# Late column groups of a layer norm: sums added on VectorE instead of summed one by one on TensorE

## The chip, the cores and the metric
The kernel runs on one core of a Trainium2 chip. The metric is the time of one execution in microseconds (us), the median over runs. The core's engines are TensorE (PE in the rows; PEld is its weight load), VectorE (DVE), ScalarE (ACT), GpSimd (POOL) and SyncE (SP), which runs the queue of weight transfers.

## The reference
Two layers of an encoder work on 544 tokens (512 of a prompt, 32 of a second request) of 1024 features. Each layer has four blocks, and each ends in a layer norm over the features:

```python
def layer_norm(x, g, b):
    xf = x.astype(jnp.float32)
    mu = jnp.mean(xf, -1, keepdims=True)
    var = jnp.mean(jnp.square(xf - mu), -1, keepdims=True)
    return ((xf - mu) * lax.rsqrt(var + EPS) * g + b).astype(x.dtype)
...
    x = layer_norm(ALPHA * x + 0.5 * swiglu(x, lw['w_ffn1_in'], lw['w_ffn1_out']), g[0], b[0])
    x = layer_norm(ALPHA * x + mix, g[1], b[1])
    x = layer_norm(ALPHA * x + memory_attend(x, mem_k, mem_v, lw['mem_w_q'], lw['mem_w_o']), g[2], b[2])
    x = layer_norm(ALPHA * x + 0.5 * swiglu(x, lw['w_ffn2_in'], lw['w_ffn2_out']), g[3], b[3])
```

So there are eight norms. Everything is float32 to the outside.

## The kernel before
Features lie on the 128 partitions in eight groups (KC = 8), tokens along the free axis (T = 544) in two halves of 272 columns (TH). The residual stream is `Y`. A float32 product is made of three fast passes: each operand is split into a rounded high part and the rest (`XH`, `XL` for the stream, `WH`, `WL` for a weight chunk), and TensorE does XH by WH, XL by WH and XH by WL. Weight chunks of 512 KB come through five slots `WR` from SyncE's queue; ScalarE copies a chunk to `WH`, GpSimd subtracts to make `WL` (L358), each in its own order of chunks.

A norm needs, for each token, the sum of y and of y squared over all 1024 features. For the first groups VectorE adds y to `YS` and the square (made by ScalarE in `SQ`) to `QS` (`residual`), under the matmuls of the block. The last one or two groups (`SPLIT`: group 7 in the norms behind the two FFNs, groups 6 and 7 behind the token mixer "wo" and the cross-attention "co") are late: their first half of tokens is finished before the second. This makes three norms of the first kind that are followed by matmuls, one that ends the kernel, and four of the second kind. TensorE sums over partitions with a matmul of plain float32 against a matrix of ones (`CST`). `norm_sums` does YS and QS of both halves, then `norm_last(.., 0)` adds the late groups of the first half, and `norm_last(.., 1)` those of the second half. The second comes inside `quad`, the first matmuls of the next block: TensorE works there on the first half of tokens chunk by chunk, as the normalized x arrives (`x_ready`): three weight tiles for each of the chunks 0 to 3, then `norm_last(.., 1)`, then the fourth tile's chunks 0 to 3 and all four tiles for chunks 4 to 7, and only then the second half of tokens.

VectorE's order in `layer_norm` is the hand-written loop over g: `mul` of chunk g, `sub` of chunk g+2, `lo` of chunk g-1 (which makes XL and counts `x_ready` up); at g = 2 it puts in `residual_last(1)`, at g = 5 `head(1)`, which reads the sums and makes mean and variance of the second half. ScalarE's order is: chunks 0 to 2 of XH and Y, `square_last` of the second half, chunk 3, then the copy of one weight chunk (`hi_to(c0 + 3)`), which lets GpSimd start on the same chunk, then chunks 4 to 7. YS, QS, SQ, MEAN and RSTD are parts of the tile `LNT`, so rows name them LNT.

Of the kernel before, what the change touches and what calls it, by code (L numbers as in the profile page):

```python
# [23 lines left out]
ALU = mybir.AluOpType  # L24
# [7 lines left out]
TH = T // 2  # L32
# [44 lines left out]
SPLIT = [(7,), (6, 7), (6, 7), (7,)]  # L77
# [38 lines left out]
def build(nc, io):  # L116
    with ExitStack() as ctx:
# [7 lines left out]
        def sem(name):  # L125
            return ctx.enter_context(nc.semaphore(name))
# [16 lines left out]
        IDENT, ONES, BLK, SEL = (CST[:, i * 128:(i + 1) * 128] for i in range(4))  # L143
# [8 lines left out]
        YS, QS, MEAN, RSTD = LNT[0], LNT[1], LNT[2], LNT[3]  # L152
        SQ = LNT[4:6]
# [94 lines left out]
        PS = ctx.enter_context(nc.psum_tensor("PS", [128, 8, 512], F32))  # L248
# [7 lines left out]
        def hs(h):  # L256
            return slice(h * TH, (h + 1) * TH)

        def ch(c, h):
            return slice(c * T + h * TH, c * T + (h + 1) * TH)  # L260
# [5 lines left out]
        w_used = [sem(f"w_used{s}") for s in range(SLOTS)]  # L266
        bank_free = [sem(f"bank_free{b}") for b in range(4)]
        names = ("const_in small_in x_in0 x_in1 x_in2 x_in3 x_hi x_ready x_done mem_in mem_hi mem_ready mem_st "
                 "group_end h_ready y_upd y_sq q_add stats_ready half_mm y_last sq_last st_s st_q st_rd var rstd ln_d y_fin "
                 "hist_in caches_in gla_in pooled pool_mm pool_hi pool_lo kr_ready krp_ok krot_mm "  # L270
                 "rq_sq rq_mm rq_v rq_r ck_in latr_hi lat_ready tanh_r gq_ok z_in z_mm z_abs z_l B_ok eb_ok kdE kd_sub kd_ok "
                 "kdt_mm kdt_ok ds_mm ds_rd sb_ok lv_e lv_x lv_E lv_mm lv_sel o_mm o_ok o_sq o_ms o_v o_r o_y o_hi o_lo "
# [4 lines left out]
        S = {n: sem(n) for n in names}  # L277

        def settle(eng):

            eng.sem_inc(S["waited"], 1)
# [5 lines left out]
        def chunk_done(l, j):  # L287

            s, n = chunk_at(l, j)
            return w_used[s], n + 2  # L290
# [12 lines left out]
        def pair(name, m):  # L303

            if name != "co":
                return m % 2, m // 2
            return CO_PAIR[m], CO_PAIR[:m].count(CO_PAIR[m])

        def split(l, i, h, g):

            return 2 * (l * SPLITS[4] + SPLITS[i]) + h * len(SPLIT[i]) + g + 1
# [51 lines left out]
        def _(pe):  # L363
# [3 lines left out]
            def mm(out, lhsT, rhs, start, stop):  # L367
                return pe.matmul(out, lhsT, rhs, start=start, stop=stop, skip_group_check=True)  # L368
# [120 lines left out]
            def norm_sums(n):  # L489

                pe.wait_ge(S["stats_ready"], n + 1)
                for h in (0, 1):
                    mm(PS[:, 4 + h, 0:TH], ONES, YS[:, hs(h)], True, False)
                    mm(PS[:, 6 + h, 0:TH], ONES, QS[:, hs(h)], True, False)

            def norm_last(l, i, h):

                for g, m in enumerate(SPLIT[i]):
                    pe.wait_ge(S["y_last"], split(l, i, h, g))
                    r = mm(PS[:, 4 + h, 0:TH], ONES, Yf[:, ch(m, h)], False, m == KC - 1)  # L500
                r.then_inc(S["st_s"], 1)
                for g, m in enumerate(SPLIT[i]):
                    pe.wait_ge(S["sq_last"], split(l, i, h, g))
                    r = mm(PS[:, 6 + h, 0:TH], ONES, SQ[m % 2][:, hs(h)], False, m == KC - 1)
                r.then_inc(S["st_q"], 1)
# [35 lines left out]
            def proj_rest(l, name, n, H, Lo, start):  # L541
                for m in range(start, KC - 2):
                    b, use = pair(name, m)
                    pe.wait_ge(*freed(l, b, name, use))
                    gemm(l, CBASE[name] + m, chunk_tiles(2 * b, H, Lo))
                parts = [(CBASE[name] + m, chunk_tiles(2 * pair(name, m)[0], H, Lo)) for m in SPLIT[n_of[name]]]
                for m, (j, tiles) in zip(SPLIT[n_of[name]], parts):
                    b, use = pair(name, m)
                    pe.wait_ge(*freed(l, b, name, use))
                    part(l, j, of(0, tiles), S["half_mm"])  # L550
                norm_sums(n)
                second_half(l, n_of[name], parts)
# [7 lines left out]
            for l in range(L):  # L560
# [20 lines left out]
                for h in (0, 1):  # L581
                    m = mm(PS[:, 4 + h, 0:TH], SMALL[0:16, SM_WA:SM_WA + 128], GA[0:16, hs(h)], True, True)
# [3 lines left out]
                for h in (0, 1):  # L586
                    m = mm(PS[:, 6 + h, 0:TH], SEL[64:128, :], GA[64:128, hs(h)], True, True)
# [16 lines left out]
                for c in (0, 1):  # L604
                    for h in (0, 1):
                        m = mm(PS[:, 4 + 2 * c + h, 0:TH], SMALL[:, SM_PW + c * 128:SM_PW + (c + 1) * 128], UP[:, ch(c, h)],
                               True, True)
# [255 lines left out]
                for i in range(5):  # L863
                    n = 128 if i < 4 else NS
                    heads = []
                    for h in range(4):
                        g, e = divmod(h, 2)
# [10 lines left out]
                    for h, out in heads:  # L878
                        a = A[:, h * NP_ + i * 128:h * NP_ + (i + 1) * 128] if i < 4 else AS[0:NS, h * NS:(h + 1) * NS]
                        m = mm(out, VT[0:n, i * 256 + h * 64:i * 256 + (h + 1) * 64], a, i == 0, True)  # L880
# [4 lines left out]
                for g in (0, 1):  # L885
                    for h in (0, 1):
                        m = mm(PS[:, 4 + 2 * g + h, 0:TH], BLK, LN_[:, g * T + h * TH:g * T + (h + 1) * TH], True, True)
# [25 lines left out]
                for i in range(4):  # L913
                    u = i % 2
                    pe.wait_ge(*freed(l, u, "memv", i // 2))
                    for s in (0, 1):
# [11 lines left out]
                        for kk in range(4):  # L928
                            w = WL[w_][:, kk * 256:(kk + 1) * 256]
                            for t in (0, 1):  # L930
                                o = (4 * s + kk) * NMEM + t * 128
                                out = PS[:, 2 * u, t * 256:(t + 1) * 256]
                                m = mm(out, MMH[:, o:o + 128], w, False, 4 * s + kk == 7)
# [552 lines left out]
        def _(ve):  # L1486
            def tt(out, a, b, op):
                return ve.tensor_tensor(out, a, b, op)  # L1488

            def stt(out, a, sc, b, op0, op1):  # L1490
                return ve.scalar_tensor_tensor(out, a, sc, b, op0, op1)  # L1491
# [17 lines left out]
            def layer_norm(l, i, scale, j0, j1):  # L1509


                n = 4 * l + i
                last = n == 4 * L - 1
                first = l * SPLITS[4] + SPLITS[i]

                def residual_last(h):
                    for g, m in enumerate(SPLIT[i]):
                        if h == 0:
                            ve.wait_ge(S["half_mm"], first + g + 1)
                        else:  # L1520
                            ve.wait_ge(*chunk_done(l, j0 + m if len(SPLIT[i]) == 2 else j0 + 21))
                        settle(ve)
                        y = Yf[:, ch(m, h)]
                        stt(y, PS[:, 2 * pair(NAME[i], m)[0] + h, 0:TH], scale, y, ALU.mult, ALU.add).then_inc(S["y_last"], 1)

                def head(h):
                    ve.wait_ge(S["st_s"], 2 * n + h + 1)
                    settle(ve)
                    ve.tensor_scalar(MEAN[:, hs(h)], PS[:, 4 + h, 0:TH], 1.0 / D, None, ALU.mult)  # L1529
                    ve.drain()  # L1530
                    tt(YS[:, hs(h)], MEAN[:, hs(h)], MEAN[:, hs(h)], ALU.mult)
                    ve.wait_ge(S["st_q"], 2 * n + h + 1)
                    settle(ve)
                    ve.drain()
                    stt(RSTD[:, hs(h)], PS[:, 6 + h, 0:TH], 1.0 / D, YS[:, hs(h)], ALU.mult,
                        ALU.subtract).then_inc(S["st_rd"], 1)
                    ve.drain()
                    ve.tensor_scalar(RSTD[:, hs(h)], RSTD[:, hs(h)], 0.0, EPS / ALPHA ** 2, ALU.max, ALU.add).then_inc(S["var"], 1)

                def sub(h, c):  # L1540
                    y = Yf[:, ch(c, h)]
                    tt(y, y, MEAN[:, hs(h)], ALU.subtract)

                def mul(h, c):
                    y = Yf[:, ch(c, h)]
                    tt(y, y, RSTD[:, hs(h)], ALU.mult).then_inc(S["ln_d"], 1)

                def lo(h, c):
                    ve.wait_ge(S["y_fin"], 16 * n + 8 * h + c + 1)
                    settle(ve)  # L1550
                    tt(XL[:, ch(c, h)], Yf[:, ch(c, h)], XH[:, ch(c, h)].bitcast(F32), ALU.subtract).then_inc(S["x_ready"], 1)

                ve.drain().then_inc(S["stats_ready"], 1)
                residual_last(0)
                head(0)

                steps = [(h, c) for h in (0, 1) for c in range(KC)]
                for g in (0, 1):
                    sub(*steps[g])
                for g, (h, c) in enumerate(steps):  # L1560
                    if c == 0:
                        ve.wait_ge(S["rstd"], 2 * n + h + 1)
                        settle(ve)
                    ve.drain()  # L1564
                    mul(h, c)
                    if g + 2 < 2 * KC:
                        sub(*steps[g + 2])
                    if g and not last:
                        lo(*steps[g - 1])
                    if g == 2:  # L1570
                        residual_last(1)
                    if g == 5:
                        head(1)
                if not last:
                    lo(1, KC - 1)
# [20 lines left out]
            for l in range(L):  # L1596
# [435 lines left out]
                for i in range(4):  # L2032
# [3 lines left out]
                    for t in (0, 1):  # L2036
                        o = i * 256 + t * D
                        j = ve.tensor_copy(MV[0][:, o:o + 256], PS[:, 2 * u, t * 256:(t + 1) * 256])
# [241 lines left out]
```

## Time and profile before

| | |
|---|---|
| median of 3 runs | 2901.59 us (2900.22 to 2901.95) |
| the profiled execution | 2903.03 us, its span 2901.3 us |
| TensorE busy | 2853.6 us, 98% of the span |
| VectorE, ScalarE, GpSimd busy | 1029.8, 928.0, 1076.6 us |
| TensorE's clock, mean over the span | 0.997 of full |

The span is what the profiler saw of the engines' work; the execution's time has 1.7 us more around it. A row of a timeline gives start, duration, engine, line, operation and tiles; in square brackets stands the idle time before it and what ended it.

### The profile page before, as it was taken

The page shows a single profiled execution, that of the slowest core. Times are in us where ns is not written, and L with a number is a line of the kernel's source. Part 1 is how long each engine was busy: PE and PEld are TensorE (multiplying, and loading weights), DVE is VectorE, ACT ScalarE, POOL GpSimd, SP SyncE. Part 2 cuts the span into 40 slices and gives each one's busy share as a digit, 9 for nine tenths or more (in the row PEclk, how much of TensorE's full clock was granted, in tenths as well). Part 3 has the DMA queues.
Part 4 walks back from the last instruction along what each step waited for, and adds up shares of the span by engine and source line. Part 5 has one row for each costly group of instructions (what it writes and reads, how often), then busy time and mean ns, then how long its engine had stood idle before and what let it go on. Part 6 is the DMA issues. An engine that isn't in the chain of part 4 may idle for free.

```text
span 2901.3 us, 53776 instructions
## 1 busy us (share of the span) xinstructions
PE 2853.6 (98%) x22522; PEld 2758.1 (95%) x22522; DVE 1029.8 (35%) x1893; ACT 928.0 (32%) x1412; POOL 1076.6 (37%) x451
## 2 busy tenths in 40 slices
PE   8999999999999999999999999999999999999997
PEld 8999999699999899999999999987999998999997
DVE  3111145644435551111241111466435364511113
ACT  3222244522335352222242222444223353522222
POOL 3333324134362333333343333241343622333441
PEclk9999999999999999999999999999999999999999
DMA  4222222122262122222222222221223511222222
GB/s 155 87 87 87 88 66 92 44 87 84 95 209 68 52 81 87 87 87 88 84 88 87 87 87 88 83 85 35 89 89 96 203 66 52 81 87 87 87 88 68
DMA packets 75705, 257.08 MB, mean 89 GB/s; under 512 B 10704, under 2 KB 15696, under 8 KB 74256
## 3 DMA queue, kind: packets, MB, share of 16 engines
q1 hardware_dynamic: 67376, 239.55, 25.9%
q10 hardware_dynamic: 8160, 15.05, 1.5%
q8 instruction: 133, 2.18, 0.3%
q14 instruction: 36, 0.29, 0.0%
HBM read 246.70 MB, written 7.87 MB: 88 GB/s over the span
## 4 chain that ended last, share of the span: by engine, by line
PE 91%; DVE 4%; DVEq 2%; issue 2%; ACT 1%; DMA 1%; ACTq 0%; POOL 0%; SPq 0%; PEldq 0%; POOLq 0%
PE PS L368 90%; DMA WR<-in_w 1%; DVEq L1564 1%; DVE Y L1488 1%; PE PS L690 1%; ACT LNT L1043 0%; DVE P L1819 0%; DVE O L1491 0%; DVE XL L1488 0%; DVEq L1530 0%; ACTq L1295 0%; DVE LNT L1491 0%; ACT P L1043 0%; DVE LNT L1529 0%; POOL WL L358 0%
## 5 line engine op out<-in xcount | busy, mean ns | idle before, releaser
L358 POOL TENSOR_TENSOR WL<-WR,WH 128x1024 fp32r<-128x1024 f32 x445 | 1071.6, 2415 | 1768.2 <-ACT WH L1043 1768.2
L368 PE MATMUL PS<-XH,WH 128*128 128x272 f32 x4192 | 918.2, 290 | 18.3 <-DVE WL L1488 12.4
L368 PE MATMUL PS<-XL,WH 128*128 128x272 f32 x4192 | 909.5, 288 | 0.0
L368 PEld LDWEIGHTS PS<-XH,WH 128*128 128x128 f32 x4192 | 673.9, 188 | 28.5 <-issue 14.9
L1043 ACT ACTIVATE WH<-WR 128x1024 fp32r<-128x1024 f32 x450 | 474.0, 1056 | 698.9 <-DMA WR<-in_w 688.2
L368 PEld LDWEIGHTS PS<-XL,WH 128*128 128x128 f32 x4192 | 674.7, 189 | 0.3
L368 PE MATMUL PS<-XH,WL 128*128 128x272 f32 x4192 | 643.6, 288 | 0.0
L368 PEld LDWEIGHTS PS<-XH,WL 128*128 128x128 f32 x4192 | 572.3, 188 | 0.0
L1488 DVE TENSOR_TENSOR LNT<-LNT,PS 128x544 f32<-128x544 f32 x88 | 63.4, 721 | 789.8 <-PE PS L368 749.3
L1043 ACT ACTIVATE LNT<-PS 128x544 f32<-128x544 f32 (+4 forms) x174 | 102.0, 596 | 728.0 <-PE PS L368 700.4
L368 PE MATMUL PS<-HL,WH 128*128 128x272 f32 x1408 | 299.0, 289 | 0.0
L368 PE MATMUL PS<-HH,WH 128*128 128x272 f32 x1408 | 298.8, 288 | 0.0
L368 PEld LDWEIGHTS PS<-HH,WH 128*128 128x128 f32 x1408 | 225.9, 189 | 0.3
L368 PEld LDWEIGHTS PS<-HL,WH 128*128 128x128 f32 x1408 | 224.5, 188 | 0.3
L1491 DVE SCALAR_TENSOR_TENSOR Y<-PS,Y 128x544 f32<-128x544 f32 (+1 forms) x76 | 47.8, 633 | 444.5 <-PE PS L368 444.5
L368 PE MATMUL PS<-HH,WL 128*128 128x272 f32 x1408 | 197.3, 288 | 0.0
L368 PEld LDWEIGHTS PS<-HH,WL 128*128 128x128 f32 x1408 | 184.6, 188 | 0.0
L1488 DVE TENSOR_TENSOR Y<-Y,LNT 128x272 f32<-128x272 f32 x256 | 117.5, 498 | 14.4 <-ACT LNT L1043 3.7
L1043 ACT ACTIVATE LNT<-LNT 128x272 f32<-128x272 f32 (+3 forms) x64 | 36.6, 572 | 205.7 <-DVEq L1912 116.2
L1488 DVE TENSOR_TENSOR LNT<-LNT 128x544 f32<-128x544 f32 (+3 forms) x76 | 81.0, 1066 | 27.6 <-ACT LNT L1043 25.5
L1043 ACT ACTIVATE Y<-Y,SMALL 128x272 f32<-128x272 f32 x128 | 76.9, 602 | 3.6 <-DVE Y L1488 3.5
L1488 DVE TENSOR_TENSOR HL<-LNT,HH 128x544 f32 (+1 forms) x88 | 72.0, 818 | 12.3 <-issue 0.3
(241 smaller groups left out, 2864.6 us busy)
## 6 DMA issues: line engine op xcount, KB each, us to landing
WR<-in_w SPq DMA_DIRECT2D x450, 512.0 KB, 3.5
Y<-in_x ACTq DMA_DIRECT2D x4, 544.0 KB, 8.5
MRAW<-in_mem ACTq DMA_DIRECT2D x2, 1024.0 KB, 4.9
MKs<-in_memk_in ACTq DMA_DIRECT2D x2, 1024.0 KB, 6.1
MVs<-in_memv_in ACTq DMA_DIRECT2D x2, 1024.0 KB, 9.8
out_mem_k<-MKp ACTq DMA_DIRECT2D x2, 1024.0 KB, 6.4
out_mem_v<-MVp ACTq DMA_DIRECT2D x2, 1024.0 KB, 9.1
out_y<-Y SPq DMA_DIRECT2D x3, 544.0 KB, 3.0
```

The costliest lines, as they stand in the source:

```text
L358: pool.tensor_tensor(WL[s][:, :], WR[s][:, :], WH[s][:, :].bitcast(F32), ALU.subtract).then_inc(lo_ready[s], 1)
L368: return pe.matmul(out, lhsT, rhs, start=start, stop=stop, skip_group_check=True)
L690: pe.transpose(PS[:, 3 * e + bank, o + (i - kb) * 128:o + (i - kb + 1) * 128], p[:, po:po + 128], IDENT)
L1043: return act.activation(out, in_, func, **kw)
L1488: return ve.tensor_tensor(out, a, b, op)
L1491: return ve.scalar_tensor_tensor(out, a, sc, b, op0, op1)
L1564: ve.drain()
```

## The change
For the second half of tokens, VectorE now adds each late group to YS right behind its residual step, and its square to QS in a new step `squares_last` at g = 3. TensorE leaves the second half out of `norm_sums`, and in `norm_last(.., 1)` does one matmul for YS and one for QS in place of one per late group and kind. The first half is treated as before.

```diff
             def norm_sums(n):
 
                 pe.wait_ge(S["stats_ready"], n + 1)
-                for h in (0, 1):
-                    mm(PS[:, 4 + h, 0:TH], ONES, YS[:, hs(h)], True, False)
-                    mm(PS[:, 6 + h, 0:TH], ONES, QS[:, hs(h)], True, False)
+                mm(PS[:, 4, 0:TH], ONES, YS[:, hs(0)], True, False)
+                mm(PS[:, 6, 0:TH], ONES, QS[:, hs(0)], True, False)
 
             def norm_last(l, i, h):
 
+                if h:
+                    pe.wait_ge(S["ys_last"], 4 * l + i + 1)
+                    mm(PS[:, 5, 0:TH], ONES, YS[:, hs(1)], True, True).then_inc(S["st_s"], 1)
+                    pe.wait_ge(S["qs_last"], 4 * l + i + 1)
+                    mm(PS[:, 7, 0:TH], ONES, QS[:, hs(1)], True, True).then_inc(S["st_q"], 1)
+                    return
                 for g, m in enumerate(SPLIT[i]):
...
                         stt(y, PS[:, 2 * pair(NAME[i], m)[0] + h, 0:TH], scale, y, ALU.mult, ALU.add).then_inc(S["y_last"], 1)
+                        if h:
+                            ve.drain()
+                            j = tt(YS[:, hs(1)], YS[:, hs(1)], y, ALU.add)
+                    if h:
+                        j.then_inc(S["ys_last"], 1)
+
+                def squares_last():
+                    for g, m in enumerate(SPLIT[i]):
+                        ve.wait_ge(S["sq_last"], split(l, i, 1, g))
+                        settle(ve)
+                        ve.drain()
+                        j = tt(QS[:, hs(1)], QS[:, hs(1)], SQ[m % 2][:, hs(1)], ALU.add)
+                    j.then_inc(S["qs_last"], 1)
...
                     if g == 2:
                         residual_last(1)
+                    if g == 3:
+                        squares_last()
```

On VectorE, in the norm behind "wo" of the first layer, the program has these rows before, from the `lo` of chunk 1 to the first step of `head(1)` (Y<-PS,Y is the late residual step, XL<-Y,XH is a `lo`):

```order
443 L1488 TENSOR_TENSOR XL<-Y,XH 128x272
444 L1491 SCALAR_TENSOR_TENSOR Y<-PS,Y 128x272 x2
445 L1488 TENSOR_TENSOR Y<-Y,LNT 128x272 x2
446 L1488 TENSOR_TENSOR XL<-Y,XH 128x272
447 L1488 TENSOR_TENSOR Y<-Y,LNT 128x272 x2
448 L1488 TENSOR_TENSOR XL<-Y,XH 128x272
449 L1488 TENSOR_TENSOR Y<-Y,LNT 128x272 x2
450 L1488 TENSOR_TENSOR XL<-Y,XH 128x272
451 L1529 TENSOR_SCALAR LNT<-PS 128x272
```

And of the changed kernel, at the same place on VectorE:

```order
445 L1493 TENSOR_TENSOR XL<-Y,XH 128x272
446 L1496 SCALAR_TENSOR_TENSOR Y<-PS,Y 128x272
447 L1493 TENSOR_TENSOR LNT<-LNT,Y 128x272
448 L1496 SCALAR_TENSOR_TENSOR Y<-PS,Y 128x272
449 L1493 TENSOR_TENSOR LNT<-LNT,Y 128x272
450 L1493 TENSOR_TENSOR Y<-Y,LNT 128x272 x2
451 L1493 TENSOR_TENSOR XL<-Y,XH 128x272
452 L1493 TENSOR_TENSOR LNT<-LNT 128x272 x2
453 L1493 TENSOR_TENSOR Y<-Y,LNT 128x272 x2
454 L1493 TENSOR_TENSOR XL<-Y,XH 128x272
455 L1493 TENSOR_TENSOR Y<-Y,LNT 128x272 x2
456 L1493 TENSOR_TENSOR XL<-Y,XH 128x272
```

Two adds stand ahead of the `lo` of chunk 2 and four ahead of that of chunk 3; behind an FFN it is one and two. On TensorE, at `norm_sums` behind the first FFN (HH and HL are its operand), the difference is:

```order
 L368 MATMUL PS<-HH,WL 128x272 x8
-L368 MATMUL PS<-LNT,CST 128x272 x4
+L368 MATMUL PS<-LNT,CST 128x272 x2
 L368 MATMUL PS<-HH,WH_66 128x272
```

Two of the four matmuls with ones are gone there, in all eight norms.

## Rows read from the trace of the kernel before
**Rows 1.** The page: busy time of the engines, and the chain by engine.
```profile
PE 2853.6 (98%) x22522; PEld 2758.1 (95%) x22522; DVE 1029.8 (35%) x1893; ACT 928.0 (32%) x1412; POOL 1076.6 (37%) x451
...
PE 91%; DVE 4%; DVEq 2%; issue 2%; ACT 1%; DMA 1%; ACTq 0%; POOL 0%; SPq 0%; PEldq 0%; POOLq 0%
```
**Rows 2.** Tile CST: matmuls with ones, min/median/max ns, two records each.
```profile
L368 PE MATMUL PS<-LNT,CST x160: 392/392/397, 406.2 to 2886.9; 128*128 128x272 f32 x160
...
L368 PE MATMUL PS<-Y,CST x48: 390/391/497, 408.8 to 2886.4; 128*128 128x272 f32 x48
```
**Rows 3.** Timeline of TensorE at `norm_sums` behind the first FFN.
```profile
405.18 1.18 PE L368 MATMUL PS<-HH,WL 128*128 128x272 f32 x8
406.19 2.00 PE L368 MATMUL PS<-LNT,CST 128*128 128x272 f32 x8
407.83 0.49 PE L368 MATMUL PS<-HH,WH 128*128 128x272 f32 x1
408.16 0.29 PE L368 MATMUL PS<-HL,WH 128*128 128x272 f32 x1
```
**Rows 4.** Timeline of VectorE in the norm behind "wo", first layer.
```profile
902.04 0.78 DVE L1491 SCALAR_TENSOR_TENSOR Y<-PS,Y 128x272 f32<-128x272 f32 x2
902.91 0.79 DVE L1488 TENSOR_TENSOR Y<-Y,LNT 128x272 f32<-128x272 f32 x2
...
904.15 0.79 DVE L1488 TENSOR_TENSOR Y<-Y,LNT 128x272 f32<-128x272 f32 x2
904.86 0.43 DVE L1488 TENSOR_TENSOR XL<-Y,XH 128x272 fp32r<-128x272 f32 x1
905.38 2.97 DVE L1488 TENSOR_TENSOR Y<-Y,LNT 128x272 f32<-128x272 f32 x2
908.28 0.43 DVE L1488 TENSOR_TENSOR XL<-Y,XH 128x272 fp32r<-128x272 f32 x1
908.63 0.43 DVE L1529 TENSOR_SCALAR LNT<-PS 128x272 f32<-128x272 f32 x1
```
**Rows 5.** Timeline of ScalarE, same norm.
```profile
903.39 0.61 ACT L1043 ACTIVATE XH<-Y,SMALL 128x272 fp32r<-128x272 f32 x1
...
904.41 1.05 ACT L1043 ACTIVATE WH<-WR 128x1024 fp32r<-128x1024 f32 x1
```
**Rows 6.** Timeline of GpSimd, same norm.
```profile
905.54 2.52 POOL L358 TENSOR_TENSOR WL<-WR,WH 128x1024 fp32r<-128x1024 f32 x1 [12.34 <-ACT WH L1043]
```
**Rows 7.** Timeline of TensorE, same norm.
```profile
904.11 0.39 PE L368 MATMUL PS<-XH,WH 128*128 128x272 f32 x1 [0.17 <-DVE XL L1488]
...
905.35 0.39 PE L368 MATMUL PS<-XH,WH 128*128 128x272 f32 x1
...
906.57 1.08 PE L368 MATMUL PS<-Y,CST 128*128 128x272 f32 x4
...
911.78 0.40 PE L368 MATMUL PS<-XH,WH 128*128 128x272 f32 x1 [0.21 <-DVE XL L1488]
```
**Rows 8.** Timeline of VectorE in the norm behind the first FFN, first layer.
```profile
416.47 0.79 DVE L1488 TENSOR_TENSOR Y<-Y,LNT 128x272 f32<-128x272 f32 x2
...
418.42 0.43 DVE L1488 TENSOR_TENSOR XL<-Y,XH 128x272 fp32r<-128x272 f32 x1
418.95 2.98 DVE L1488 TENSOR_TENSOR Y<-Y,LNT 128x272 f32<-128x272 f32 x2
```
**Rows 9.** Timelines of GpSimd and of TensorE, that norm.
```profile
419.10 2.53 POOL L358 TENSOR_TENSOR WL<-WR,WH 128x1024 fp32r<-128x1024 f32 x1 [11.47 <-ACT WH L1043]
...
425.35 0.39 PE L368 MATMUL PS<-XH,WH 128*128 128x272 f32 x1 [0.75 <-DVE XL L1488]
```
**Rows 10.** Stretches in the first attention: busy us, then PEclk, DMA share, GB/s.
```profile
562.90:564.90 2.00, 0.00 (x0) 0.01 (x1) 1.90 (x7) 0.60 (x2) 0.00 (x0) 1.00 0.00 0
565.40:568.70 3.30, 3.30 (x9) 1.53 (x8) 0.92 (x6) 1.02 (x4) 0.00 (x0) 0.50 0.00 0
```
**Rows 11.** Timeline of TensorE at the end of that gap.
```profile
564.92 0.80 PE L368 MATMUL PS<-LNT 128*128 128x512 f32 x1 [2.03 <-DVE BL L1488]
```
**Rows 12.** Timeline of VectorE in the last norm, second layer's last FFN.
```profile
2885.57 0.44 DVE L1491 SCALAR_TENSOR_TENSOR Y<-PS,Y 128x272 f32<-128x272 f32 x1 [0.15 <-PE PS L368]
```

More of the change, by code:

```diff
@@ L268, in build @@
         names = ("const_in small_in x_in0 x_in1 x_in2 x_in3 x_hi x_ready x_done mem_in mem_hi mem_ready mem_st "
-                 "group_end h_ready y_upd y_sq q_add stats_ready half_mm y_last sq_last st_s st_q st_rd var rstd ln_d y_fin "
+                 "group_end h_ready y_upd y_sq q_add stats_ready half_mm y_last sq_last ys_last qs_last st_s st_q st_rd var rstd ln_d y_fin "
                  "hist_in caches_in gla_in pooled pool_mm pool_hi pool_lo kr_ready krp_ok krot_mm "
```

## The prediction
> **What bounds the kernel.** The page comes first: TensorE is busy 98% of the span and makes 91% of the chain that ended last [rows 1]. So a matmul that goes away is worth its time, as long as TensorE doesn't wait at that place anyway. Then the tile of the ones matrix, for what the change removes [rows 2], and then the timelines of the four engines around the late groups of one norm, since TensorE's two waits there are for VectorE's `lo` steps [rows 7]. The reader is to see that in the first half of `quad` TensorE follows VectorE: its third chunk waits (904.11, 0.17 idle), its fourth starts at 905.35, 0.06 behind the end of the `lo` of 904.86 (+0.43) [rows 4, 7], and the sixth waits again (911.78). I work the norms with two late groups (four of them, behind "wo" and "co") on this one, since each repeats it.
>
> **What TensorE saves.** Eight records of plain float32 stand for the four matmuls of `norm_sums`. The eight fast ones ahead took 1.01 us to the next start, 0.126 each; the next pair after the sums starts at 408.16, so its first really began at 408.03: 1.84 us for four, 0.46 each [rows 3]. The late groups of the second half are 1, 2, 2, 1 a layer. Each norm loses two matmuls in `norm_sums`; `norm_last` of the second half goes from two per late group to two, so loses two more where two groups are late and none behind the FFNs. In all 8 x 2 + 4 x 2 = 24, that is 11.0 us. The 0.92 us out of `norm_sums` lie ahead of both engines: TensorE's `norm_last(.., 0)` comes earlier, with it the mean and everything VectorE does in the first half. I give all eight norms this 0.92 and work the rest in the old trace's clock, taking 0.92 off at the end.
>
> **What VectorE adds, two late groups.** A step behind a drain starts 0.52 after the one ahead (904.86 to 905.38), one that needs none 0.35 (0.79 for two, 0.44 of it the second) [rows 4]. The late residual part took 0.87 (902.04 to 902.91). Now it is step, drain, add, step, drain, add, drain: 0.52 + 0.35 + 0.52 + 0.52 = 1.91, so +1.04. `squares_last` has two adds, each behind a drain: +1.04 again. So the `mul` of chunk 3 moves from 902.91 to 903.95, that of chunk 4 from 904.15 to 906.23, and the `lo` of chunk 3 from 904.86 to 906.94. The squares themselves are no wait: they are done on ScalarE ahead of 904.
>
> **Where it lands.** ScalarE's chunk 3 waits for that `mul`, so XH moves from 903.39 to 904.43 and the weight copy behind it from 904.41 to 905.45 [rows 5]; GpSimd's subtraction, which starts as the copy ends, from 905.54 to 906.58 [rows 6]. Before, it came 0.68 us behind the start of the `lo` of chunk 3. There it hit the pair of 905.38, which took 2.97 us where two such steps take 0.79, and ended at 908.35, 0.29 behind the end of GpSimd's step (908.06) [rows 4, 6]. That hold was cheap, because TensorE had the sums and the fourth tile to do. Now GpSimd starts 0.36 us ahead of the `lo` of chunk 3, and the `lo` is held. GpSimd's step takes 2.37 without its own wait of 0.15, so it ends between 908.95 and 909.3, by whether it first lets the `sub` ahead of it finish; either way the `lo` starts at about 909.2 (0.22 behind, as at 908.28) and ends at 909.6. TensorE starts chunk 3 at 909.66, not 905.35. It is idle from 906.28 (chunk 2 started at 905.15, nine matmuls) for 3.4 us.
>
> The Trainium skill (SBUF — State Buffer, "Who interferes with whom") says that VectorE with both inputs in SBUF and GpSimd share a port pair under an exclusive lock, where the first to start holds it for its whole instruction. By that rule the order of these two starts decides, and the trace agrees (2.97 us against 0.79).
>
> From there TensorE has nine matmuls, two sums and 24 matmuls to the sixth chunk: 33 x 0.126 + 0.92 = 5.07 us. VectorE's side for the same chunk: the first sum is out at 909.66 + 1.13 + 0.7 (0.23 between its two passes, 0.39 the second [rows 2], 0.1 to be seen) = 911.5, and `head(1)` to the sixth chunk took 3.15 (908.63 to 911.78): 914.65, the same. So the sixth chunk starts at 914.73, less 0.92 is 913.81 against 911.78: **+2.03 us** a norm. Behind it TensorE is the slower of the two, so nothing is given back. Four norms: **+8.1 us**.
>
> **One late group, three norms.** The `lo` of chunk 3 moves by 2 x 0.52 from 418.42 to 419.46, GpSimd's step by 0.52 from 419.10 to 419.62 [rows 8, 9]. Here the `lo` is still first, by 0.16 us; GpSimd waits for it (0.31) and ends at 422.14 in place of 421.63; the held steps are now `mul` and `sub` in place of `sub` alone (0.35 more). So +0.86 behind it, less 0.92: **-0.06** each, -0.2 for three. Were GpSimd first, the same sum as above gives 421.43 + 5.07 = 426.5 against 425.35 [rows 9], +1.15 each: the upper end of this term is +3.4.
>
> **The last norm** has no GpSimd step and no matmul behind it, VectorE works to the end from 2885.57 on [rows 12]: +1.04 - 0.92 = **+0.1**. The sum so far is 8.1 - 0.2 + 0.1 = +8.0 us.
>
> **The clock.** The longest gap between matmuls in the body before is 2.03 us [rows 11], it comes twice (once a layer), and behind each the granted clock is 0.50 for 3.3 us, that is 1.2 GHz, where it was 1.00 ahead and in the gap [rows 10]. The new gap is 3.4 us and no other norm of before has one. In a stretch at half clock TensorE does half its work, 1.7 us lost; below nothing can't be, above it could be twice, with two stretches on end. I take one full stretch a gap: 4 x 1.7 = **+6.8**. Since TensorE is what limits behind the gap, nothing hides it.
>
> The Trainium skill (TensorE: Matmul & The Clock Gate, Part 1, "HAM oscillation — how this bites in real kernels") warns that each idle wait which is long enough makes the next work start cold. The two stretches of the trace agree; without that rule the sum stays at +8.0 us.
>
> Sum: 8.0 + 6.8 = +14.8. The profiled execution would go from 2903.03 to 2917.8 (span 2901.3 to 2916.1), the median, 1.4 below it, from 2901.59 to **2916.4 us**.
>
> **Rivals.** *The clock stays* at 1.00 in these gaps, as they stand among dense matmuls and not in a loose attention stage: +8.0, 2909.6 us. Chance 0.20. *The `lo` escapes:* if GpSimd starts 0.4 us later than I have it, or VectorE is let in ahead of it, then the `lo` of chunk 3 ends at 907.37 and TensorE's chunk 3 starts at 907.43; the sixth chunk follows VectorE (`head` from about 910.2, +3.15), 912.4 after the 0.92, that is +0.6 a norm, about 2904 us, which the measurement can hardly tell from no change. Chance 0.13. *The saving stays:* VectorE's adds are covered and TensorE's 24 matmuls come off whole, 2890.6 us; it decides if TensorE reached the third and fourth chunks later than VectorE by 2.1 us, and the rows have it waiting there instead [rows 7]. Chance 0.05. *Worse:* GpSimd is first behind the FFNs too (+3.4), or the clock is low for more than one stretch: 2920 or more. Chance 0.12. My forecast has 0.50.
>
> **Range and chances.** From the escape to the worse case: 2906 to 2921 leaves out the two cheap cases and little of the dear one. A measurement here tells about 0.2%, 5.8 us. Faster is the saving that stays, 0.05. Within 0.2% is the escape and a little of the rest, 0.15. Slower is all else, 0.80.
>
> **What would show it.** In the profile after: eight records less at the ones of each norm behind "wo" and "co", four behind an FFN; in the four norms the XL of chunk 3 (or the `sub` and it) stretched to GpSimd's end, and a row of TensorE with 3 us idle before it, released by VectorE's XL; behind the FFNs the XL of chunk 3 not stretched; mean clock under 0.997, with stretches at 0.50 behind these gaps. I am wrong if the pair held by GpSimd is still the one behind the `lo` of chunk 3, or if no new low stretch is seen.

## The result and the profile after

| | before | changed |
|---|---|---|
| median of 4 runs | 2901.77 us (2900.22 to 2902.76) | 2918.10 us (2915.65 to 2919.37) |
| profiled execution, its span | 2903.03, 2901.3 us | 2919.37, 2917.6 us |
| mean clock of TensorE | 0.997 | 0.992 |

The change makes the kernel slower: the ratio is 1.0056, 95% interval 1.0044 to 1.0068. The forecast was 2916.4 us.

The page of the changed kernel, engines and chain, against [rows 1]: TensorE has 48 instructions less and is busy 1.6 us less, at a span 16.3 us longer.

```profile
PE 2852.0 (98%) x22474; PEld 2757.4 (95%) x22474; DVE 1038.9 (36%) x1917; ACT 930.0 (32%) x1412; POOL 1078.6 (37%) x451
...
PE 91%; DVE 4%; DVEq 2%; issue 1%; ACT 1%; DMA 1%; ACTq 0%; SPq 0%; PEldq 0%
```

The matmuls with ones, against [rows 2]: 24 records less in each of the two groups, which are the 24 matmuls (two records each).

```profile
L368 PE MATMUL PS<-LNT,CST x136: 390/392/661, 406.6 to 2903.6; 128*128 128x272 f32 x136
...
L368 PE MATMUL PS<-Y,CST x24: 390/391/393, 408.3 to 2894.6; 128*128 128x272 f32 x24
```

And at `norm_sums` behind the first FFN four records in place of the eight of [rows 3]:

```profile
406.62 1.08 PE L368 MATMUL PS<-LNT,CST 128*128 128x272 f32 x4
```

Now the norm behind "wo" of the first layer. VectorE, against [rows 4]. The adds are the rows that write LNT; `lo` of chunk 3 is the XL at 908.07.

```profile
900.94 0.43 DVE L1496 SCALAR_TENSOR_TENSOR Y<-PS,Y 128x272 f32<-128x272 f32 x1
901.46 0.44 DVE L1493 TENSOR_TENSOR LNT<-LNT,Y 128x272 f32<-128x272 f32 x1
901.82 0.43 DVE L1496 SCALAR_TENSOR_TENSOR Y<-PS,Y 128x272 f32<-128x272 f32 x1
902.35 0.44 DVE L1493 TENSOR_TENSOR LNT<-LNT,Y 128x272 f32<-128x272 f32 x1
902.88 0.79 DVE L1493 TENSOR_TENSOR Y<-Y,LNT 128x272 f32<-128x272 f32 x2
903.59 0.43 DVE L1493 TENSOR_TENSOR XL<-Y,XH 128x272 fp32r<-128x272 f32 x1
904.12 0.96 DVE L1493 TENSOR_TENSOR LNT<-LNT 128x272 f32<-128x272 f32 x2
905.17 2.98 DVE L1493 TENSOR_TENSOR Y<-Y,LNT 128x272 f32<-128x272 f32 x2
908.07 0.43 DVE L1493 TENSOR_TENSOR XL<-Y,XH 128x272 fp32r<-128x272 f32 x1
...
912.02 0.44 DVE L1547 TENSOR_SCALAR LNT<-PS 128x272 f32<-128x272 f32 x1 [2.29 <-PE PS L368]
```

ScalarE's copy and GpSimd's step there, against [rows 5, 6]:

```profile
904.38 1.04 ACT L1048 ACTIVATE WH<-WR 128x1024 fp32r<-128x1024 f32 x1
...
905.50 2.34 POOL L358 TENSOR_TENSOR WL<-WR,WH 128x1024 fp32r<-128x1024 f32 x1 [12.61 <-ACT WH L1048]
```

TensorE, against [rows 7]: its third and its fourth chunk of the first half.

```profile
904.08 0.39 PE L368 MATMUL PS<-XH,WH 128*128 128x272 f32 x1 [1.25 <-DVE XL L1493]
908.55 0.60 PE L368 MATMUL PS<-XH,WH 128*128 128x272 f32 x1 [3.07 <-DVE XL L1493]
...
910.76 2.02 PE L368 MATMUL PS<-LNT,CST 128*128 128x272 f32 x4
```

The row of 2.98 us holds a `mul` and a `sub`, and it stands one group earlier than the row of 2.97 us in [rows 4]: ahead of the `lo` of chunk 3, not behind it. TensorE's fourth chunk starts 16.91 us behind `norm_sums` (891.64) where it was 13.52 (891.83 to 905.35), 3.39 later; the forecast was 4.31 - 0.92 = 3.39. The two sums, 2.02 us for four records where four took 1.08, show the clock. Stretches of that norm and, last, of the whole low stretch of its counterpart in the second layer (columns as in [rows 10]):

```profile
905.50:907.60 2.10, 0.00 (x0) 0.00 (x0) 2.10 (x2) 1.12 (x2) 2.10 (x1) 1.00 0.00 0
907.70:908.50 0.80, 0.00 (x0) 0.00 (x0) 0.80 (x2) 0.00 (x0) 0.15 (x1) 0.50 0.00 0
908.60:914.50 5.90, 5.90 (x22) 5.44 (x23) 3.28 (x9) 1.63 (x4) 0.00 (x0) 0.50 0.00 0
914.60:918.00 3.40, 3.40 (x29) 3.40 (x29) 3.12 (x9) 3.26 (x7) 0.00 (x0) 1.00 0.00 0
...
2351.60:2358.30 6.70, 4.28 (x15) 3.82 (x16) 4.25 (x7) 1.75 (x4) 1.72 (x1) 0.50 0.00 0
```

The clock falls to half (1.2 GHz) while TensorE is still idle, and stays there for 6.8 us, of which it works 5.9 here and 4.3 in the second layer: 22 records of matmuls in 5.9 us, against 29 in 3.4 right behind. A fast matmul is not twice as dear there. The first two rows below stand six matmuls apart at half clock, the last two six apart at full clock:

```profile
909.17 0.43 PE L368 MATMUL PS<-XH,WL 128*128 128x272 f32 x1
...
910.53 0.43 PE L368 MATMUL PS<-XH,WL 128*128 128x272 f32 x1
...
914.57 0.29 PE L368 MATMUL PS<-XL,WH 128*128 128x272 f32 x1
...
915.32 0.29 PE L368 MATMUL PS<-XL,WH 128*128 128x272 f32 x1
```

That is 1.36 us against 0.75, or 0.227 against 0.125 a matmul: fast matmuls lose 45% of their time at half clock, not half of it.

Behind the first FFN, where one group is late, VectorE and GpSimd, against [rows 8, 9]:

```profile
418.99 0.43 DVE L1493 TENSOR_TENSOR XL<-Y,XH 128x272 fp32r<-128x272 f32 x1
419.52 2.79 DVE L1493 TENSOR_TENSOR Y<-Y,LNT 128x272 f32<-128x272 f32 x2
...
419.14 2.52 POOL L358 TENSOR_TENSOR WL<-WR,WH 128x1024 fp32r<-128x1024 f32 x1 [11.07 <-ACT WH L1048]
```

Here the `lo` is ahead of GpSimd's step, by 0.15 us (418.99 to 419.14; forecast 0.16), and passes unheld.

To see where the time went I take the distance from one `norm_sums` to the next (the start of the first of these rows in each norm) in both traces and subtract. Intervals that begin with a norm behind "wo" or "co": +4.71, +4.35, +4.05, +3.91, together **+17.0 us**. The one that begins behind the first layer's second FFN: -0.07. The two that hold the token mixers: -0.61 and -0.58. From the last norm to the end +0.14, ahead of the first +0.43. Such intervals compare one execution with one other. Those that hold a token mixer scatter most. One reason is the low stretch behind the attention's gap [rows 10]: in the second layer the interval is -2.12 and -2.10 in experiments 5 and 7, whose profiles lack that stretch, against -0.58 here, so the stretch is worth some 1.5 us there.

### The profile page after: what moved, and what is told of

It is laid out like the page before. It is cut to its first block, busy times and chain, and to the rows that moved or that the text cites. A ratio compares the mean times of both kernels' runs of the same rounds, so it can differ in the third digit from the quotient of the medians.

```text
span 2917.6 us, 53740 instructions
## 1 busy us (share of the span) xinstructions
PE 2852.0 (98%) x22474; PEld 2757.4 (95%) x22474; DVE 1038.9 (36%) x1917; ACT 930.0 (32%) x1412; POOL 1078.6 (37%) x451
## 4 chain that ended last, share of the span: by engine, by line
PE 91%; DVE 4%; DVEq 2%; issue 1%; ACT 1%; DMA 1%; ACTq 0%; SPq 0%; PEldq 0%
PE PS L368 90%; DVEq L1582 1%; DMA WR<-in_w 1%; DVE Y L1493 1%; PE PS L695 1%; ACT LNT L1048 0%; DVE P L1839 0%; DVE XL L1493 0%; DVE LNT L1493 0%; DVE O L1496 0%; ACTq L1300 0%; DVEq L1531 0%; ACT P L1048 0%; DVEq L1540 0%; DVE LNT L1496 0%
## 5 line engine op out<-in xcount | busy, mean ns | idle before, releaser
L1493 DVE TENSOR_TENSOR Y<-Y,LNT 128x272 f32<-128x272 f32 x256 | 117.0, 496 | 14.8 <-ACT LNT L1048 3.7
L1493 DVE TENSOR_TENSOR LNT<-LNT 128x544 f32<-128x544 f32 (+2 forms) x88 | 86.8, 987 | 28.1 <-ACT LNT L1048 24.6
L1048 ACT ACTIVATE XH<-Y,SMALL 128x272 fp32r<-128x272 f32 x112 | 68.6, 612 | 32.1 <-DVE Y L1493 25.2
```

Of the source, the lines that this page charges most:

```text
L1048: return act.activation(out, in_, func, **kw)
```

## The experiments

The ratios below are to the pooled runs of the kernel before, whose median is 2901.8 or 2901.9 us. "Low" means a granted clock of 0.50.

**1. GpSimd's step later.** The changed kernel with ScalarE's weight copy moved by one chunk.

```diff
-                        if c == 3 and not last:
+                        if c == 4 and not last:
                             hi_to(c0 + 3)
```

> The changed kernel with one line moved: ScalarE copies the next weight chunk behind chunk 4 of the first half instead of behind chunk 3, so GpSimd's subtraction starts about 2.3 us later and VectorE's lo of chunk 3 is ahead of it. No engine's work changes. Theory (the lo is held by GpSimd's step, and the gap lowers the clock): no gap of 3 us in TensorE, at most about 1.2 us ahead of the third and fourth chunks, no half-clock stretch behind the four norms; GpSimd's step now holds a step of the second half's mean, so about 1 us a norm with two late groups is left: about 2906 us (2903 to 2909). Rival (VectorE's longer work ahead of the lo is the cost by itself): nothing changes, 2917 to 2919 us.

Measured: 2905.62 us, ratio 1.0015 (1.0005 to 1.0024). VectorE and GpSimd in the same norm:

```profile
906.32 0.80 DVE L1493 TENSOR_TENSOR Y<-Y,LNT 128x272 f32<-128x272 f32 x2
907.03 0.43 DVE L1493 TENSOR_TENSOR XL<-Y,XH 128x272 fp32r<-128x272 f32 x1
...
908.94 2.35 POOL L358 TENSOR_TENSOR WL<-WR,WH 128x1024 fp32r<-128x1024 f32 x1 [14.88 <-ACT WH L1048]
```

The pair takes 0.80 again and the `lo` comes 1.9 us ahead of GpSimd. All of VectorE's adds are there and 12.5 of the 16.3 us are gone, so most of the loss comes from the order of these two starts, not from the adds by themselves. The four intervals are +1.38, +1.07, +1.07, +1.44 (the forecast was about 1). The expectation missed in one thing: the clock did fall in two of the four norms, behind waits of TensorE of only 1.25 and 0.90 us (the rows' own numbers) with nine matmuls between:

```profile
905.23 0.39 PE L368 MATMUL PS<-XH,WH 128*128 128x272 f32 x1 [1.25 <-DVE XL L1493]
907.52 0.42 PE L368 MATMUL PS<-XH,WH 128*128 128x272 f32 x1 [0.90 <-DVE XL L1493]
...
907.90:911.20 3.30, 3.30 (x14) 2.95 (x12) 1.19 (x4) 1.97 (x4) 2.26 (x1) 0.50 0.00 0
```

These two are the ones at 1.38 and 1.44. In them TensorE's sums come so late that GpSimd's step (908.94 to 911.29 above) holds no step of VectorE; in the other two it holds one of the mean, as expected.

**2. The kernel before, with GpSimd's step earlier.** Nothing of the change is in it.

```diff
                         if c == 2:
                             square_last(j, 1)
-                        if c == 3 and not last:
+                        if c == 2 and not last:
                             hi_to(c0 + 3)
```

> The kernel before, no add and no sum moved, but ScalarE's weight copy stands one chunk earlier, behind the squares of the late groups and ahead of chunk 3, so that GpSimd's subtraction starts ahead of the lo of chunk 3. Theory: the lo of chunk 3 is held, TensorE's fourth chunk starts about 2.2 us later in all seven norms that are followed by matmuls; the sixth about 1.7 us later with two late groups and 0.8 with one: +9.4 us without the clock, 2911 us; with low stretches behind gaps of about 2.3 us up to 9 us more, 2911 to 2920. Rival (where GpSimd's step falls does not matter, VectorE catches up behind it): within 2 us of 2901.8.

Measured: 2920.03 us, ratio 1.0065 (1.0048 to 1.0082). The same loss or a little more, with no add and no matmul touched; the forecast ended at 2920. Below are, for the norm behind "wo", VectorE's held row and the `lo` of chunk 3, GpSimd's step, TensorE's fourth chunk and the stretch behind it, at half clock. The last line is the stretch behind the gap in the norm of the first layer's second FFN, the one place of seven where the clock was not lowered.

```profile
906.88 2.97 DVE L1488 TENSOR_TENSOR Y<-Y,LNT 128x272 f32<-128x272 f32 x2
909.76 0.43 DVE L1488 TENSOR_TENSOR XL<-Y,XH 128x272 fp32r<-128x272 f32 x1
...
907.03 2.51 POOL L358 TENSOR_TENSOR WL<-WR,WH 128x1024 fp32r<-128x1024 f32 x1 [11.07 <-ACT WH L1043]
...
910.25 0.59 PE L368 MATMUL PS<-XH,WH 128*128 128x272 f32 x1 [2.02 <-DVE XL L1488]
...
909.80:913.10 3.30, 2.85 (x11) 2.74 (x12) 1.54 (x5) 1.12 (x2) 0.00 (x0) 0.50 0.00 0
...
1463.50:1467.00 3.50, 3.50 (x25) 3.34 (x26) 2.44 (x7) 1.12 (x2) 0.00 (x0) 1.00 0.02 5
```

The edit also puts ScalarE's XH of chunk 3 behind the weight copy, but that is not what the `lo` waits for: XH is written by 907.46 (906.86 + 0.60), 2.3 us ahead of it. All seven norms that are followed by matmuls have a gap of 2.02 us here, and behind six of them stands a stretch at 0.50 of 3.4 us. With two late groups the intervals are +3.00, +3.34, +3.17, +3.30 (forecast 1.7 and the clock); at the one FFN norm whose clock stayed, +0.90 (forecast 0.8).

**3. The gap filled.** The changed kernel with matmuls that nobody reads in front of the wait for the fourth chunk.

```diff
                 for c in range(KC):
...
+                    if c == 3 and n % 4 in (2, 3):
+                        for _ in range(24):
+                            mm(PS[:, 1, 0:TH], WH[j0 % SLOTS][:, 0:128], XH[:, ch(0, 0)], True, True)
                     pe.wait_ge(S["x_ready"], 16 * n + c + 1)
```

> The changed kernel with 24 extra matmuls (3.0 us of weights and operands that are there, into a bank that is free and overwritten later) in front of TensorE's wait for the fourth chunk, in the four norms with two late groups. They fill the gap of 3.4 us almost whole, so nothing waits for them. Theory (of the 4.3 us a norm, 2.0 are the gap and 2.3 the half clock behind it): the gap stays, filled, no half-clock stretch behind it, and the time falls by 4 x 2.3 = 9.3 to about 2909 us (2907 to 2911). Rival (the half clock costs nothing, VectorE's chain is the limit behind the gap and all 4.3 us are its delay): 2917 to 2919 us.

Measured: 2911.09 us, ratio 1.0030 (1.0018 to 1.0041), 7.0 us under the changed kernel, 0.1 above the range given. A stretch of 12 us over the same place, in each layer, has the clock at 1.00 throughout:

```profile
904.00:916.00 12.00, 10.62 (x79) 9.95 (x78) 10.21 (x21) 6.18 (x12) 2.39 (x1) 1.00 0.11 41
...
2346.00:2358.00 12.00, 11.88 (x88) 11.42 (x89) 10.36 (x21) 6.93 (x13) 2.40 (x1) 1.00 0.01 2
```

The four intervals are +2.14, +2.20, +2.24, +2.23. This is the change in these norms without the clock: 8.8 us, where I had 8.1. The rest of the 17.0 is the clock: 8.2 us, or 2.57, 2.15, 1.81 and 1.68 norm by norm, where I had 6.8 in the prediction and 9.3 in this expectation. The medians give less for it, 7.0 us; the profiled executions differ by 7.0 too, as the other intervals of this one are 1.2 us longer than those of the changed kernel.

**4. The sums only moved.** The kernel before; what `norm_sums` did for the second half is now the beginning of `norm_last` of the second half. VectorE is untouched.

```diff
-                for h in (0, 1):
-                    mm(PS[:, 4 + h, 0:TH], ONES, YS[:, hs(h)], True, False)
-                    mm(PS[:, 6 + h, 0:TH], ONES, QS[:, hs(h)], True, False)
+                mm(PS[:, 4, 0:TH], ONES, YS[:, hs(0)], True, False)
+                mm(PS[:, 6, 0:TH], ONES, QS[:, hs(0)], True, False)

             def norm_last(l, i, h):

+                if h:
+                    mm(PS[:, 5, 0:TH], ONES, YS[:, hs(1)], True, False)
+                    mm(PS[:, 7, 0:TH], ONES, QS[:, hs(1)], True, False)
```

> The kernel before with VectorE untouched: the two sums of YS and QS of the second half are moved out of norm_sums to the head of norm_last of the second half, so all 88 matmuls with ones stay and no add is made. Theory (what leaves norm_sums brings the whole first half 0.92 us forward; at norm_last it is covered by TensorE's waits for the sixth chunk): about -0.9 us in the three norms behind FFNs, -0.35 in the four with two late groups, -0.9 in the last norm, about 2896.5 us (2895 to 2899). Rival (the matmuls cost TensorE the same wherever they stand): 2901 to 2902.5 us.

Measured: **2895.83 us**, ratio 0.9981 (0.9971 to 0.9990): faster than both kernels. TensorE behind "wo": the same wait of 0.17 ahead of the third chunk as in [rows 7], twelve records in a row, and no wait for the sixth chunk.

```profile
900.42 0.40 PE L368 MATMUL PS<-XH,WH 128*128 128x272 f32 x1 [0.17 <-DVE XL L1490]
902.90 1.08 PE L368 MATMUL PS<-LNT,CST 128*128 128x272 f32 x4
903.81 1.08 PE L368 MATMUL PS<-Y,CST 128*128 128x272 f32 x4
904.73 1.08 PE L368 MATMUL PS<-LNT,CST 128*128 128x272 f32 x4
```

The intervals: -0.54, -0.43, -0.49, -0.50 with two late groups (forecast 0.35), -0.95 behind the FFN, -0.91 from the last norm to the end (forecast 0.9). This profile lacks the low stretch of the first layer's attention, so the time is read from the medians: 6.1 us gained.

**5. The change behind the FFNs alone.** Each of its places has a condition like this one; in `norm_sums` the second half stays where two groups are late.

```diff
-                        if h:
+                        if h and len(SPLIT[i]) == 1:
                             ve.drain()
```

> The change made only where one group is late (behind the two FFNs of each layer); the four norms with two late groups are as before. Theory (all of the loss is in the four norms where the lo is held): -0.06 us in three norms, +0.1 in the last, no half-clock stretch at any norm: 2901.7 us (2900.5 to 2903). Rival (each norm pays its share, 16.3 us over eight norms): 2908 to 2910 us.

Measured: 2901.91 us, ratio 1.0001 (0.9991 to 1.0010). The four norms with two late groups carry the whole loss; theirs are -0.01 to +0.04 here. Behind the first layer's second FFN it is +0.29 and from the last norm to the end +0.28, where I had -0.06 and +0.1. This profile has no low stretch in either attention, which makes up for it in this execution.

**6. Half the adds.** VectorE adds to YS; QS and the late squares stay on TensorE.

```diff
-                    pe.wait_ge(S["qs_last"], 4 * l + i + 1)
-                    mm(PS[:, 7, 0:TH], ONES, QS[:, hs(1)], True, True).then_inc(S["st_q"], 1)
+                    mm(PS[:, 7, 0:TH], ONES, QS[:, hs(1)], True, False)
+                    for g, m in enumerate(SPLIT[i]):
+                        pe.wait_ge(S["sq_last"], split(l, i, h, g))
+                        r = mm(PS[:, 7, 0:TH], ONES, SQ[m % 2][:, hs(1)], False, m == KC - 1)
+                    r.then_inc(S["st_q"], 1)
...
-                    if g == 3:
-                        squares_last()
```

> Half of the change: VectorE adds the late groups to YS, but their squares stay with TensorE, which does QS and each late square in norm_last of the second half. Against the kernel with the sums only moved (2895.8 us) TensorE has 12 matmuls with ones (5.5 us) less and VectorE 12 adds more. Theory (an add ahead of the lo of chunks 2 and 3 costs its 0.52 us whether or not anything is held, since TensorE waits for VectorE there, and two adds move GpSimd's step as far as the lo, so nothing is held): per norm against before -0.4 with one late group, +0.1 with two, -0.4 in the last: 2900.8 us (2899.5 to 2902), and no half-clock stretch at the norms. Rival (TensorE's matmuls are what counts, adds that don't meet GpSimd are free): 2890 to 2892 us.

Measured: 2902.71 us, ratio 1.0001 (0.9992 to 1.0011), 0.7 above the range given. The intervals with two late groups are +0.11, +0.20, +0.17, +0.12 (forecast +0.1) and the last -0.38 (forecast -0.4); the norm behind the first layer's second FFN gave -0.02 where I had -0.4. That 0.4 lies ahead of everything that was changed in VectorE's work. Its `head(0)` reads the first half's sums 2.81 us behind `norm_sums` (1440.90 to 1443.71), where in the changed kernel it is 2.44 (1448.33 to 1450.77), though TensorE's rows of these sums stand at the same distances in both. In experiment 5 the same norm has 0.45 us of idle two steps later:

```profile
1450.77 0.44 DVE L1547 TENSOR_SCALAR LNT<-PS 128x272 f32<-128x272 f32 x1 [1.69 <-PE PS L368]
...
1443.71 0.44 DVE L1550 TENSOR_SCALAR LNT<-PS 128x272 f32<-128x272 f32 x1 [2.06 <-PE PS L368]
...
1443.55 0.44 DVE L1497 SCALAR_TENSOR_TENSOR LNT<-PS,LNT 128x272 f32<-128x272 f32 x1 [0.45 <-issue]
```

The lines are of the changed kernel, of this run and of experiment 5. What delays VectorE there stays open; it is the 0.4 us that both miss. Against experiment 4 it has 12 matmuls with ones less and is 6.9 us slower, so the rival is out: the adds cost more than those matmuls even where GpSimd starts behind the `lo` of chunk 3, as it does in all seven norms here.

**7. The squares one step later.**

```diff
-                    if g == 3:
+                    if g == 4:
                         squares_last()
```

> The changed kernel with squares_last one step later, at g = 4, behind the lo of chunk 3 instead of ahead of it. No engine's work changes. Theory: the lo is ahead of GpSimd's step again and is not held; with two late groups the second add is held instead, TensorE waits for QS about 1.5 us in norm_last, and the sixth chunk starts 1.15 us later than before; behind the FFNs nothing changes: +4.5 us, 2906.4 us (2904.5 to 2909, the upper part if the clock still falls once or twice). Rival (the adds cost the same wherever they stand ahead of head(1)): 2917 to 2919 us.

Measured: 2905.59 us, ratio 1.0012 (1.0002 to 1.0022). VectorE behind "wo": the `lo` of chunk 3, then the two adds, the second held; and TensorE's sum of QS, which waits for them.

```profile
903.35 0.43 DVE L1493 TENSOR_TENSOR XL<-Y,XH 128x272 fp32r<-128x272 f32 x1
903.88 2.96 DVE L1493 TENSOR_TENSOR LNT<-LNT 128x272 f32<-128x272 f32 x2
...
906.89 0.73 PE L368 MATMUL PS<-LNT,CST 128*128 128x272 f32 x2 [1.21 <-DVE LNT L1493]
```

The intervals are +0.99, +1.06, +1.07, +1.11 (forecast 1.15), and 904 to 912 us have the clock at 1.00. The same adds on the same engine cost a quarter of what they do one step earlier.

## Why the prediction came out as it did

- **The removed matmuls and the 0.92 us.** Right: 24 matmuls are gone, and experiment 4, which keeps all of them and has only the 0.92 us out of `norm_sums`, shows that this shift comes through whole where no matmul follows (-0.91 at the end) and behind an FFN (-0.95).
- **VectorE's adds, +1.04 and +1.04.** Right: 902.04 to 902.91 in [rows 4] is 900.94 to 902.88 now, 1.94 (forecast 1.91); `squares_last` takes 1.05 (904.12 to 905.17).
- **GpSimd ahead of the `lo` of chunk 3 with two late groups, behind it with one.** Right, and the point on which all hung: margins of 0.36 and 0.16 us were forecast. The held steps after are those of 905.17, the `lo` follows at 908.07. In the trace the margin is 0.38: without the hold the `lo` would have started at 905.88 (905.17 + 0.71), GpSimd did at 905.50. Experiments 1 and 2 show the cause from both sides: GpSimd's step later takes most of the loss away, earlier brings it into the kernel before. By the rule of the Trainium skill that I weighed (SBUF — State Buffer, "Who interferes with whom": the first to start holds the shared pair for its whole instruction), the order of starts decides. The trace agrees: with GpSimd behind the `lo` (the kernel before, experiments 1, 6 and 7) the `lo` passes, with GpSimd ahead of it (the changed kernel, experiments 2 and 3) it waits for GpSimd's end.
- **The four norms without the clock, +2.03 each.** Nearly right: 2.20 (experiment 3), 0.7 us short in all.
- **One late group, -0.06; the last norm, +0.1.** Right by size: -0.07 behind the FFN that can be read alone, +0.14 at the end, no difference in the medians of experiment 5. The other two FFN norms lie in intervals with a token mixer, -0.61 and -0.58, and no run separates the two parts.
- **The clock, 4 x 1.7 = 6.8 us.** Right that it falls behind all four gaps. The mechanism is off in one step and the size in part luck: I took one full stretch of 3.3 us at TensorE's full work; there were two on end, 6.8 us, which I had put among the rivals at 2920 us or more. Two things kept it cheaper. It begins inside the gap, so TensorE works for only 5.95, 5.10, 4.28 and 4.13 us of it. And of that 45% is lost, not half: 2.7, 2.3, 1.9 and 1.9 us, against the measured 2.57, 2.15, 1.81 and 1.68. The sum is 8.2 us by the intervals, 7.0 by the medians. That the stretch can begin inside a gap stood already in the second layer of the kernel before, whose gap ends at 2002.64:

```profile
2002.40:2002.60 0.20, 0.00 (x0) 0.00 (x0) 0.17 (x2) 0.00 (x0) 0.00 (x0) 0.50 0.00 0
```

- **The sum.** +14.8 forecast, +16.3 measured in the medians and in the spans: both terms of the four norms were a little small (0.7 and 1.4 us by the intervals), and the other intervals gave 0.7 back where I had 0.1, so a part of the misses cancels.

## What to carry to other kernels

Ahead of adding work to VectorE, look at what GpSimd does in the next few microseconds: a step of VectorE with two inputs in SBUF that would start behind a GpSimd step like this one waits for all of it (2.98 us for two steps that take 0.79), and a delay of 1 us can change which step that is. Price a new gap of TensorE twice, as the wait and as the half clock behind it; here the second was nearly as dear as the first. And before trading TensorE's work for another engine's, see if it can stand where TensorE waits anyway: moving two sums a norm won 6 us, removing 24 matmuls lost 16.

## What the runs showed of the hardware

- A held step of VectorE ends about 0.3 us behind GpSimd's (908.35 to 908.06 in [rows 4, 6]); GpSimd in turn waits only for the VectorE step in flight (its 2.37 us become 2.52) and gets in between two that follow 0.35 apart.
- The gaps of 3.07 us (as the rows show them) lowered the clock four times in four, to 0.50 for 6.8 us. Gaps of 2.02 us in dense matmuls did it six times in seven, for 3.4 us (experiment 2). The wait of 1.25 us ahead of the third chunk, which stands ahead of each gap of 3.07 us, never did it alone: experiments 3 and 6 have it in all four norms and no low stretch there.
- What I had not expected: two waits of 1.25 and 0.90 us close together did it two times in four (experiment 1). And the gap in the attention, 2.03 to 2.39 us long, has a low stretch in or behind it in 11 of the 18 places of the nine profiles. It is there in both layers of the kernel before, of the changed kernel and of experiments 3 and 6, in one layer in experiments 1, 2 and 4, and in none in experiments 5 and 7. These are the two places in experiment 7:

```profile
566.00:570.00 4.00, 3.97 (x23) 2.72 (x24) 2.70 (x11) 1.59 (x6) 0.00 (x0) 1.00 0.01 4
2001.90:2006.00 4.10, 4.06 (x24) 2.81 (x25) 2.80 (x11) 1.68 (x6) 0.00 (x0) 1.00 0.01 4
```

So gaps of this size do not act alike from one profile to the next. At the 1.5 us that such a stretch was worth in the second layer, this would be part of the scatter of 3 us between runs of one kernel. That is an estimate, as only one execution of each kernel has a trace.
